# Half of the level differences on GpSimd, and a reordered gated prior, in a two-block transformer kernel

### What is the reference?

```python
bcum = jnp.cumsum(gc, axis=-2)                       # recurrence of the first mixer
diff = bcum[..., :, None, :] - bcum[..., None, :, :]
decay = jnp.exp(jnp.where(tri, diff, -jnp.inf))
attn = jnp.einsum('zbhtk,zbhtsk->zbhts', qc, decay * kc[..., None, :, :])
...
gate = jax.nn.sigmoid(rmsnorm(x, norm_ple_g[i]) @ w_ple_gate[i])   # the gated prior
x = x + (p[i] @ w_ple[i]) * gate
```

### What does the change do?

GpSimd computes both key differences of each of the seven levels, in a loop of its own with a semaphore `lev_keys`. VectorE keeps the two query differences, and ScalarE's exponential waits for both. In the gated prior the cast of block 59 (`PGATE + 5`) moves from GpSimd to ScalarE, behind `gain_root(1)`; `gate_sig(2)` moves ahead of one `row_square`, and `gate_sig(3)` ahead of `gain_bias(0)`. The semaphores `frow_loaded` and `frow2_set` become one.

```diff
-HI_POOL = (1, 59)
+HI_POOL = (1,)
...
             hi(HI_POOL[0])
+            pool.wait_ge(sem("lev_diff"), 1)
+            for n in range(1, len(LEVELS) + 1):
+                B = LEVELS[n - 1]
+                H = B // 2
+                k = qk[n % 2][:, 1, :].rearrange("p (r b s) -> p r b s", r=8, s=B)
+                fk, bk = (x.rearrange("p h t s -> p (h t) s").rearrange("p r (b s) -> p r b s", s=B) for x in (kf, kb))
+                mf, mb = middles(B)
+                if n >= 2:
+                    pool.wait_ge(sem("lev_mm"), n - 1)
+                nc.gpsimd.tensor_tensor(k[:, :, :, 0:H], mf, fk[:, :, :, 0:H], ALU.subtract)
+                nc.gpsimd.tensor_tensor(k[:, :, :, H:B], bk[:, :, :, H:B], mb, ALU.subtract).then_inc(sem("lev_keys"), 1)
+            pool.wait_ge(sem("lev_keys"), len(LEVELS))
...
-                if n == 0:
-                    hi(HI_POOL[1])
...
             def level_exp(n):
                 act.wait_ge(sem("lev_diff"), n + 1)
+                if n:
+                    act.wait_ge(sem("lev_keys"), n)
...
             row_square(3, 0, 0)
+            gate_sig(2)
             row_square(3, 0, 1)
-            gate_sig(2)
             row_square(3, 1, 0)
+            gate_sig(3)
             gain_bias(0)
-            gate_sig(3)
             a_.preload_act_table_set("natural_log_exp_and_others")
             gain_root(0)
             row_square(3, 1, 1)
             gain_bias(1)
             gain_root(1)
+            hi(PGATE + 5)
...
                 v_.tensor_tensor(q[:, :, :, H:B], f1[:, :, :, H:B], mf, ALU.subtract)
-                fk, bk = (x.rearrange("p r (b s) -> p r b s", s=B) for x in (kfr, kbr))
-                v_.tensor_tensor(k[:, :, :, 0:H], mf, fk[:, :, :, 0:H], ALU.subtract)
-                v_.tensor_tensor(q[:, :, :, 0:H], mb, b0[:, :, :, 0:H], ALU.subtract)
-                v_.tensor_tensor(k[:, :, :, H:B], bk[:, :, :, H:B], mb, ALU.subtract).then_inc(sem("lev_diff"), 1)
+                v_.tensor_tensor(q[:, :, :, 0:H], mb, b0[:, :, :, 0:H], ALU.subtract).then_inc(sem("lev_diff"), 1)
...
-                dve.wait_ge(sem("lev_diff"), len(LEVELS) + 1)
+                dve.wait_ge(sem("lev_keys"), len(LEVELS))
```

More of the change, by code:

```diff
@@ L420, in ffn @@
                     ada(ADA_AT[0][-1][0])
-                    sp.dma_start(frow, A["final_norm_g"].partition_broadcast(P)).then_inc(sem("frow_loaded"), 16)
+                    sp.dma_start(frow, A["final_norm_g"].partition_broadcast(P)).then_inc(sem("frow_ready"), 16)
                 if f == 2:
@@ L469, in raw_count, with level_rows, middles @@
             return 16 * (b // 3 + 1 + extra) + 16 * i
+        Ef, Eb = E[:, 0:4], E[:, 4:8]
+        kf = kin[:, 0:4].rearrange("p h (t s) -> p h t s", t=2)
+        kb = kin[:, 4:8].rearrange("p h (t s) -> p h t s", t=2)
+        def level_rows(x, off, B):
+            return x.rearrange("p h t s -> p (h t) s")[:, :, off:off + P].rearrange("p r (b s) -> p r b s", s=B)
+        def middles(B):
+            f0, b0 = level_rows(Ef, 0, B), level_rows(Eb, 0, B)
+            return (x[:, :, :, B // 2:B // 2 + 1].broadcast_to([P, 8, P // B, B // 2]) for x in (f0, b0))
         @block.gpsimd
@@ L483, in _ @@
                 nc.gpsimd.memset(kblk[64 * (1 - m):64 * (1 - m) + 64, :, m, :], 0.0).then_inc(sem("kblk_zero"), 1)
-            pool.wait_ge(sem("frow_loaded"), 16)
-            nc.gpsimd.tensor_tensor(frow2, frow, frow, ALU.mult).then_inc(sem("frow2_set"), 1)
+            pool.wait_ge(sem("frow_ready"), 16)
+            nc.gpsimd.tensor_tensor(frow2, frow, frow, ALU.mult).then_inc(sem("frow_ready"), 1)
             for n, (at, ready) in enumerate(((16, (sem("gate_set"), 1)), (40, (sem("mod_set"), 2)), (64, (sem("gate_set"), 2)))):
@@ L1156, in angles @@
                     v_.tensor_scalar(red, red, 3.1415925, -3.1415925, ALU.min, ALU.max).then_inc(sem("gamma_then_angles"), 1)
-            Ef, Eb = E[:, 0:4], E[:, 4:8]
             qh = hqT.rearrange("p h (t s) -> p h t s", t=2)
-            kf = kin[:, 0:4].rearrange("p h (t s) -> p h t s", t=2)
-            kb = kin[:, 4:8].rearrange("p h (t s) -> p h t s", t=2)
-            kfr, kbr = (x.rearrange("p h t s -> p (h t) s") for x in (kf, kb))
             def qk_of(n):
@@ L1183, in diffs @@
                 H = B // 2
[L1184 to L1192, removed]
+                q = qk[n % 2][:, 0, :].rearrange("p (r b s) -> p r b s", r=8, s=B)
+                f1, b0 = level_rows(Ef, 1, B), level_rows(Eb, 0, B)
+                mf, mb = middles(B)
                 v_.tensor_tensor(q[:, :, :, H:B], f1[:, :, :, H:B], mf, ALU.subtract)
-                fk, bk = (x.rearrange("p r (b s) -> p r b s", s=B) for x in (kfr, kbr))
-                v_.tensor_tensor(k[:, :, :, 0:H], mf, fk[:, :, :, 0:H], ALU.subtract)
-                v_.tensor_tensor(q[:, :, :, 0:H], mb, b0[:, :, :, 0:H], ALU.subtract)
-                v_.tensor_tensor(k[:, :, :, H:B], bk[:, :, :, H:B], mb, ALU.subtract).then_inc(sem("lev_diff"), 1)
+                v_.tensor_tensor(q[:, :, :, 0:H], mb, b0[:, :, :, 0:H], ALU.subtract).then_inc(sem("lev_diff"), 1)
             def scaled(n):
@@ L1534, in _ @@
             lo(PGATE + 4)
-            dve.wait_ge(sem("frow2_set"), 1)
+            dve.wait_ge(sem("frow_ready"), 17)
             for n, (t, c) in enumerate(HALVES):
```

### What did one profiled run look like?

One profiled execution on the slowest core, in us unless ns is written; L12 is line 12 of the kernel. 1 busy time (PEld: TensorE's weight loads), 2 busy tenths in 40 slices (PEclk: granted clock), 3 DMA queues, 4 the chain that ended last, 5 costly groups with the idle time before them and its releaser, 6 DMA issues.

```text
span 988.4 us, 14404 instructions
## 1 busy us (share of the span) xinstructions
PE 948.7 (96%) x5679; PEld 831.5 (84%) x5679; DVE 798.9 (81%) x1065; ACT 530.0 (54%) x677; POOL 13.5 (1%) x15
## 2 busy tenths in 40 slices
PE   6989978999999999899999999999999999999998
PEld 6989846888888887788888888988889888888887
DVE  5797995699999996878988888888974777775655
ACT  4878355654444546655444446556566464544442
POOL 1000000000000000000000000000000000000000
PEclk9999999999999999899999999999999999999999
DMA  8764321678778867289888955643433458765651
GB/s 247 225 194 129 128 86 43 196 256 322 257 264 298 306 226 212 86 273 336 294 309 316 347 147 146 197 143 123 129 129 110 147 170 296 237 229 191 200 186 43
DMA packets 141307, 201.97 MB, mean 204 GB/s; under 512 B 13392, under 2 KB 111690, under 8 KB 141258
## 3 DMA queue, kind: packets, MB, share of 16 engines
q1 hardware_dynamic: 140730, 199.72, 60.9%
q0 software_dynamic: 528, 1.59, 0.4%
HBM read 200.23 MB, written 1.06 MB: 204 GB/s over the span
## 4 chain that ended last, share of the span: by engine, by line
PE 68%; DVE 18%; ACT 7%; issue 5%; DMA 2%; SPq 0%; DVEq 0%; ACTq 0%
PE psX L1870 22%; PE psX L1835 12%; PE psA L2156 6%; PE psA L2157 6%; PE psA L2163 6%; DVE wlo L1020 4%; ACT whi L508 3%; DMA raw<-in_w_in 2%; PE psX L1847 1%; PE psX L1849 1%; PE psX L1848 1%; PE psX L1840 1%; PE psX L1841 1%; PE psX L1842 1%; DVE scr L1213 1%
## 5 line engine op out<-in xcount | busy, mean ns | idle before, releaser
L1020 DVE TENSOR_TENSOR wlo<-raw,whi 128x2048 fp32r<-128x2048 f32 x151 | 345.0, 2288 | 78.9 <-ACT whi L508 78.3
L508 ACT CAST whi<-raw 128x2048 fp32r<-128x2048 f32 x149 | 284.2, 1912 | 101.1 <-PE psA L2163 80.4
L1870 PE MATMUL psX<-hboth,whi 128*128 128x512 f32 x960 | 228.4, 390 | 0.3 <-DVE modT L1026 0.3
L1870 PEld LDWEIGHTS psX<-hboth,whi 128*128 128x128 f32 x960 | 178.1, 188 | 36.0 <-DVE modT L1026 0.4
L1835 PEld LDWEIGHTS psX<-hboth,wlo 128*128 128x128 f32 x1184 | 151.0, 191 | 4.7
L1835 PE MATMUL psX<-hboth,wlo 128*128 128x256 f32 x1184 | 153.7, 283 | 0.0
L757 ACT COPY scr<-psX 128x512 f32<-128x512 f32 x60 | 35.2, 587 | 147.7 <-PE psX L1835 147.7
L2156 PE MATMUL psA<-whi,oh 128*128 128x512 f32 x264 | 103.3, 391 | 0.0
L2157 PE MATMUL psA<-whi,ol 128*128 128x512 f32 x264 | 103.2, 391 | 0.0
L2163 PE MATMUL psA<-wlo,oh 128*128 128x512 f32 x264 | 68.1, 389 | 0.0
L2163 PEld LDWEIGHTS psA<-wlo,oh 128*128 128x128 f32 x264 | 49.5, 188 | 10.4
(11 more groups left out here) (376 smaller groups left out, 1495.4 us busy)
## 6 DMA issues: line engine op xcount, KB each, us to landing
raw<-in_ffn_w SPq DMA_DIRECT2D x66, 1024.0 KB, 5.3
scr<-in_ada_w SPq DMA_DIRECT2D x36, 1024.0 KB, 7.4
raw<-in_w_in SPq DMA_DIRECT2D x33, 1024.0 KB, 5.7
raw<-in_w_ffn_gate SPq DMA_DIRECT2D x11, 1024.0 KB, 5.2
raw<-in_w_ffn_up SPq DMA_DIRECT2D x11, 1024.0 KB, 5.3
raw<-in_w_ffn_down SPq DMA_DIRECT2D x11, 1024.0 KB, 5.0
raw<-in_w_out SPq DMA_DIRECT2D x8, 1024.0 KB, 5.1
raw<-in_w_ple_gate SPq DMA_DIRECT2D x4, 1024.0 KB, 5.5
```

What stands on the lines that cost most here:

```text
L508: a_.copy(whi[b % 3][:, :], raw[b % 3][:, :]).then_inc(sem("hi_ready"), 1)
L1020: v_.tensor_tensor(wlo[b % 3][:, :], raw[b % 3][:, :], whi[b % 3][:, :].bitcast(F32), ALU.subtract).then_inc(sem("lo_ready"), 1)
L1870: pe.matmul(psX[:, 2 * n + t, :], kview(whi[b % 3], KT)[:, k, P * t:P * t + P], hboth[:, k, :, :].rearrange("p x s -> p (x s)"), start=(k ...
```

### What were the times without the change?

| | before |
|---|---|
| time, median of 3 runs | 989.96 us (989.69 to 990.25) |
| the profiled execution's own time | 990.19 us |
| its span | 988.4 us |
| TensorE (PE) busy | 948.7 us, 96% |
| VectorE (DVE) busy | 798.9 us, 81% |
| ScalarE (ACT) busy | 530.0 us, 54% |
| GpSimd (POOL) busy | 13.5 us, 1% |
| chain that ended last | PE 68%, DVE 18%, ACT 7%, issue 5%, DMA 2% |

### What was predicted before the run?

The prediction took VectorE and TensorE, running nearly level, to bound the first mixer's level stretch. It summed 989.96 + 1.3 (levels) - 0.1 (gated prior) to about 991.2 us, range 987.8 to 995.0.

### Did it help?

The edit cost 0.54% of the run time.

The changed kernel took 995.30 us, the median of 4 runs (994.31 to 996.27), against 989.83 us (989.07 to 990.25) for the kernel before. The ratio is 1.0054, with a 95% interval of 1.004 to 1.0068. It is slower by 5.5 us, beyond the forecast range. The profiled execution took 994.31 us, with a span of 992.5 us; that is 4.1 us more than the span before.

A forecast was written before the change was run, and what follows sets the result against it.

The forecast's parts named there:

- the choice of a value between: Level rounds: 6.45 us with placing overlapped, 7.7 where it isn't; about +1.3 us taken over four rounds.
- TensorE and VectorE run nearly level: First mixer's levels: VectorE repeats every 7.0 us, TensorE's rounds are 7.3, so a faster VectorE gains little before the last.
- The most that could be won: Last level: placing waits for TensorE until about 113.4 but began at 115.42, so at most 2.0 us.
- the two engines seem to exclude each other: Levels: VectorE and GpSimd seem unable to overlap; if so, a round costs 6.45 us, or 7.7 without placing overlapped.
- A key difference at 0.95 us: Levels: each difference given to GpSimd costs about 0.95 us, 1.9 a level, from its 1.89 us product of 1024 columns.
- the first key difference holds up the first scaling: First level: the first key half lies where the first scaling releases an idle TensorE, which starts about 1 us later.
- Over the four rounds: Rounds up to the last level, each a weight block's low half plus a level: -1 to +4 us, about +1.3 taken.
- The gated prior at -0.1 us: Gated prior: the cast leaving GpSimd frees a VectorE sum, but of 1.6 us only 0.3 is left; counted -0.1.

The follow-up runs named there:

- the levels' part alone: Key differences on GpSimd, gated prior as in the kernel before; against the kernel before: 996.18 us, ratio 1.0067.
- the prior's part alone: Changed kernel with both key differences back on VectorE, reordered gated prior kept; against the kernel before: 991.89 us, ratio 1.0012.

### Why was the prediction wrong?

The forecast was 991.2 us with a range of 987.8 to 995.0, and a change of less than 0.2% was the likeliest outcome; the changed kernel took 995.30 us against 989.83. Two steps failed: the price of a key difference on GpSimd, taken as 0.95 us, which was about 1.4 us at the short runs of the last levels; and the choice of a value between a round in which GpSimd works beside VectorE's placing and one in which it doesn't, where no key difference ran beside a placing. The main cause is that a VectorE operation with both inputs in SBUF and a GpSimd operation that reads SBUF exclude each other, and GpSimd needs longer for a difference than VectorE. Every key difference handed to GpSimd freed 0.6 us of VectorE, and 13 of the 14 then stopped a two-input operation of VectorE for 0.85 to 1.36 us. With the whole change the stretch from the first level's subtraction to the last placing grew from 55.44 to 60.75 us, and VectorE's own differences from 0.69 to as much as 2.04 us. With GpSimd writing a constant in the same places, under the same waits, they stayed at 0.69 us and the stretch was 54.22 us; with both key differences back on VectorE it was 55.50 us.

- **That TensorE and VectorE run nearly level, so that a faster VectorE gains little: right.** With the exclusion removed and two differences fewer on VectorE per level, VectorE waited for TensorE by up to 1.7 us a round and the kernel took 990.43 us against 990.22 us, no measurable gain. The most that could be won was put at 2.0 us, from TensorE's last level matmuls, taken to end at 113.4; their row ends at 113.59 (started at 111.64, 1.95 long), which makes it 1.8. The run won 1.2 us there, and its last placing did wait for TensorE. That run leaves the subtractions out, so it shows where the limit lies and not a kernel to use.
- **That the two engines seem to exclude each other: right, and left too much as an "if".** It was read from one pair of rows, a sum that showed 2.34 in place of 0.69 us beside GpSimd's cast. With exclusion and no overlap the forecast's own sum gave 7.7 us for a round (a weight block's low half, the differences, the scaling and the placing of a level), and with placing overlapped 6.45; it took a value between. 7.7 should have been the centre. The rounds measured 7.8 to 8.5 us and show no overlap: key differences are released by TensorE just when VectorE is in its low half or its differences, and then both take turns. The Trainium skill, "SBUF — State Buffer", section "Who interferes with whom", states this rule: a VectorE instruction with two SBUF inputs contends with a GpSimd instruction that reads SBUF and not with one that only writes it, and a VectorE instruction with at most one SBUF input doesn't contend outside VectorE's two-port performance modes. The traces agree: a VectorE difference took up to 2.04 us beside subtractions and 0.69 beside memsets, and a sum with one input in PSUM took 0.69 beside GpSimd's product of 1.90 us. No run here shows the two-port modes.
- **A key difference at 0.95 us: the term that was mis-sized.** It was half of GpSimd's 1.89 us for 1024 neighbouring columns. That held for long runs only (a run is a stretch of neighbouring elements, 64 long in the first level and halved from level to level). Where the runs are 8 and 4 elements long, GpSimd's operations that came first, and so didn't wait, took 1.17 and 1.28 us (seen with the levels' part alone); at 2 and 1 they show 1.98, of which about 0.55 is VectorE's turn, so about 1.4. With runs of 64 in all levels, the same instructions and as many elements, the stretch to the last placing was 58.17 us in place of 60.75, and the kernel 992.58 us: ratio 1.0029 to before, in place of 1.0054. So of the 5.3 us about 2.6 belong to short runs and 2.7 to exclusion with long ones. The Trainium skill, "GPSIMD Engine Reference", section "3.1 Elementwise — side-by-side cycle accounting", gives about 2.6 cycles an element for `tensor_tensor` and names no length of runs; with the 1.2 GHz that it names that makes an estimate of 1.1 us for 512 elements. The traces have it on either side, 0.95 us with long runs and 1.4 with short ones.
- **That the first key difference holds up the first scaling, so that TensorE starts about 1 us later: right.** The first scaling shows 2.08 us in place of 1.22, and TensorE's first level matmul starts 2.14 us after the scaling's start in place of 1.28, 0.86 later. The key difference that arrived during the low half goes ahead of the scaling.
- **"Over the four rounds -1 us at best and +4 at worst; I take about +1.3": too low at both middle and top.** The four rounds took 32.71 us in place of 28.02, so +4.69, and with the levels ahead of them +5.31. With a key difference at 0.95 us the whole stretch grew by 2.7 us (the kernel in which GpSimd used runs of 64 in every level), so even at the forecast's price the middle was too low.
- **The gated prior at -0.1 us: not told apart by the times, and a little more than that in the traces.** With the prior's part alone the kernel took 991.89 us against 990.22, ratio 1.0012 with an interval of 0.9996 to 1.0028, not told apart. In its trace, as in the two others with this code whose first sigmoids weren't held up by weights, the way from the first update of `x` to the norm's first scaling is 10.2 us in place of 10.7: freeing the sum from the cast gave 0.5 us where 0.3 had been counted. Up to the second block's gate and up pair 0.2 to 0.5 us of it were left. The new order of the sigmoids did eat the rest, as forecast: that sum now waits 1.3 us for its square. With the key differences on GpSimd and the prior as before, the kernel took 996.18 us.
- **Where it went:** the loss isn't taken up later. Attention and recurrence output behind the last placing took 68.64 us in place of 68.57, and everything from the second block's first gate and up pair on 572.82 in place of 572.83. That last stretch isn't always the same: it took 572.8 to 572.9 us in three traces (before, the change, the levels' part alone) and 574.5 in the three others, all of which have the prior's part. TensorE stood idle for 2.02 us at one norm near 600 us in the two kinds alike, and its granted clock around it was 1.00 in the first three and 0.71 to 0.73 in the others. Whether the prior's new order makes this likelier stays open: the change's own trace has it too and kept its clock.

### What carries over to other kernels?

Before elementwise work is given to GpSimd, look at what VectorE does at that moment: if both read SBUF and VectorE has two SBUF inputs, the work isn't moved but put in the same line, at GpSimd's slower rate. Here VectorE went undisturbed only where GpSimd just wrote (memset), or where VectorE was idle or had one input in PSUM; and even then TensorE left little to win. Cost a GpSimd operation from a row with the same access pattern, not the same element count; and a row that shows an operation at over three times its usual duration beside another engine's is to be taken at its full price.

### What did the runs show that was not expected?

- GpSimd's time for 512 columns grows with shorter runs, 0.95 to about 1.4 us, while VectorE's is 0.68 to 0.69 us for runs from 64 down to 1.
- A VectorE operation on a single column went along: an operation on one column with its inputs in SBUF, behind a low half, shows 1.13 us in place of 0.15 beside a key difference. This short operation paid the full wait too.
- The attention stage of the first mixer varies from execution to execution, whatever was changed: from the last placing to the transposes ahead of the first feed-forward stage it took 68.57, 68.64, 68.32 and 68.59 us in four traces, with a mean granted clock of 0.93 to 0.95 from 120 to 190 us, and 66.58 us in the two others, with 0.98. With the 1.7 us that came or went near 600 us, differences of 2 us between single executions of these kernels say nothing by themselves.
